# A decoder layer with retrieved experts on one core: a ninth slot in the gather ring, and fixed places for the next tile's work

## The chip, the cores and the metric

The kernel runs on 1 core of one Trainium2 chip. The metric is the time on the device in microseconds (us), the median of several executions. Before the change it is 1750.55 us (three runs, 1748.62 to 1754.4 us).

## The reference, cut to what matters

512 tokens of width 1024 go through one layer in float32: a short gated convolution beside a sparse attention, one output projection, and then a channel mixer that retrieves experts. The mixer is most of the time:

```
q = (xt @ wq).reshape(t, 8, 2, 128)                       # 8 heads, two halves of a key each
sc = einsum('thcd,hcnd->thcn', q, subkeys)                # 128 scores for each half
sv, si = top_k(sc, 16)
cand = sv[:, :, 0, :, None] + sv[:, :, 1, None, :]        # 256 candidates a head
best, bi = top_k(cand, 16)
eidx = i1 * 128 + i2                                      # 128 experts a token
gate = softmax(best)
h = einsum('td,tkd->tk', x, u[eidx])                      # u: 16384 x 1024
out = einsum('tk,tkd->td', gate * gelu(h), v[eidx])       # v: 16384 x 1024
```

The attention has a compressed branch, a selected branch and a window branch. At this length the last two see every causal key, so both are dense causal attention over 8 heads of width 64. Each token's mixer needs the output of its attention, its norm and its own top-k before its experts can be fetched.

## The kernel before, in words

**Tiles, gathers and the ring.** The tokens are four tiles of 128. Each tile needs 128 x 128 expert rows. u and v lie side by side in memory (`uv`, 8 KB a row), and one indirect DMA of GpSimd fetches 128 rows, 1 MB: 128 gathers a tile, 512 in all. A gather takes one expert for each of 128 (token, pass) places, so its rows belong to 32 tokens in four blocks. It lands in one of the `RING` = 8 slots of `ring`, 1 MB each. Gather n may be issued when gather n - 8 has been used (semaphore `v_used`), and the first of a pass of 32 waits for its indices (`idx_ready`). A tile has four passes of 32 gathers, and each pass needs two heads of top-k.

**What is done with a gather.** TensorE spreads the tokens' activations over the partitions (`spread_x`, two matmuls with the selection matrix `sel` from ScalarE, into one of two PSUM buffers, `turn` and `att_ps`). VectorE multiplies the u half of the slot by it and sums (`gather_work`, "the dot" below). After every fourth dot (a group, `GRP` = 4) VectorE and ScalarE compute the gelu (`gelu`: four small instructions, with a tanh on ScalarE between), and TensorE adds the four v halves into `acc` (`values_out`, "the v sum"), which frees the four slots one by one. TensorE has issued `spread_x` of gather n + 2 before dot n + 1, and the v sum of a group stands at the start of the next group, ahead of that `spread_x`.

**Front work.** All that a tile needs ahead of its first gather (attention, output projection, norm, the query projections `pq`, the key scores `ps`, top-k) is "front work". For tile 0 it runs alone, ahead of the gathers (`first_plan`, `AHEAD`). For tile t + 1 it is laid into the 128 places between the gathers of tile t, and goes on into its own first gathers (`later_plan`, 256 places, put into `INSIDE` by `schedule`). A place is the point in each engine's program just behind the work for one gather. At place g an engine does its gather work, then the front steps listed there, in order. Nothing but these lists and semaphores sets the order; every engine runs its list in order and a step that waits holds what stands behind it.

Before, the plan of a later tile begins at place 34 (`SHADOW`). Compressed attention takes 5 places, then one head every two places (16 heads: 8 for each of two branches), the norms and projection 10, then one query head every 9 places from place 84, and one top-k step every 3 places from place 88. The three top-k steps of a head are `keys` (top 16 of two lists of 128), `cand` (top 16 of 256), and `place` with `gates` (indices and gates). After every second head `q_turn` on TensorE turns the indices and `q_out` on VectorE copies them out, both at the same place. Steps therefore stand behind any of the four dots of a group. For tile 0, the rest of its own top-k is laid one step every two places from place 1.

**At the edge of two tiles** the operand `xcat` of `spread_x` changes. `x2_hi` (ScalarE, place 126) waits for the last `spread_x` of the old tile, `x2_lo` (VectorE, place 127) follows, and `spread_x` of the new tile's first gather waits for it. On TensorE that `spread_x` stands ahead of the old tile's last v sum. At places 1 and 2 of the new tile VectorE does `finish` (adds `acc`) and `final_norm` of the old one.

**Weights.** The 16 half-heads of `wq` (512 KB each) go through `stream`, which has `WQ_SLOTS` = 6 slots. `wq_plan` lets even tiles take the heads upward and odd tiles downward, so that what the slots still hold at the edge is not loaded again: 16 loads for the first tile, 10 for each later one. SyncE issues these loads, the loads of `xh` (the residual rows) and the stores, in one order.

Of the kernel before, what the change touches and what calls it, by code (L numbers as in the profile page):

```python
# [34 lines left out]
HEADS, GROUPS, HD = 8, 2, 64  # L35
# [7 lines left out]
PH = 8  # L43
# [3 lines left out]
EPS = 1e-6  # L47
NEG = -1e30
GELU_C = float(np.sqrt(2.0 / np.pi))
RING = 8  # L50
GRP = 4
PASSES = PH // 2
PER = KTOT // PASSES
# [1 line left out]
NQ = PASSES * GPP  # L55
# [1 line left out]
ZG = 3  # L57
SELS = 3
SLOTS = 4
WQ_SLOTS = 6  # L60
KEYS = 2


# [9 lines left out]
NBH = len(BRANCH_HEADS)  # L73
# [129 lines left out]


FIRST_PS = 5
SHADOW = 34


def later_plan():

    plan, put = plan_of(2 * NQ)
    at = SHADOW
    put(at, "pe", "cmp_scores")
    put(at + 1, "dve", "cmp_shift")
    put(at + 1, "act", "cmp_exp")
    put(at + 2, "pe", "cmp_turn")
    put(at + 2, "act", "cmp_turned")  # L220
    put(at + 2, "dve", "cmp_coef")
    put(at + 3, "pe", "cmp_values")
    put(at + 4, "dve", "cmp_out")
    for n in range(NBH + 2):
        gap = at + 5 + 2 * n
        if n >= 1 and n - 1 < NBH:
            put(gap, "pe", "turn", n - 1)
            put(gap, "act", "turned", n - 1)
            put(gap + 1, "pe", "values", n - 1)
            put(gap + 1, "act", "value_out", n - 1)  # L230
        if n < NBH:
            put(gap, "pe", "scores", n)
            put(gap + 1, "dve", "max", n)
            put(gap + 1, "act", "exp", n)
        if n in (HEADS, NBH):
            put(gap + 2, "dve", "branch", n // HEADS - 1)
    at += 5 + 2 * NBH + 3
    put(at, "dve", "att_norm")
    for half in range(2):
        put(at + half, "pe", "yc", half)  # L240
        put(at + 1 + half, "dve", "add_yc", half)
        put(at + 4 + half, "pe", "ya", half)
        put(at + 5 + half, "dve", "add_ya", half)
        put(at + 7 + half, "pe", "x2_turn", half)
        put(at + 8 + half, "act", "x2_turned", half)
    put(at + 2, "pe", "att_turn")
    put(at + 3, "dve", "att_turned")
    put(at + 7, "dve", "norm2")
    put(at + 9, "dve", "x2_scale")
    at += 10  # L250
    for h in range(PH):
        put(at + 9 * h, "pe", "pq", h, 0)
        put(at + 9 * h + 1, "pe", "pq", h, 1)
        put(at + 9 * h + 2, "act", "pq_out", h)
        put(at + 9 * h + 2, "pe", "ps", h)
        put(at + 9 * h + 3, "act", "ps_out", h)
    for n in range(3 * PH):
        put_topk(put, n, at + 4 + 3 * n)
    put(NQ - 2, "act", "x2_hi")
    put(NQ - 1, "dve", "x2_lo")  # L260
    return plan


# [18 lines left out]
def schedule():  # L282


    first, plan = first_plan(), later_plan()
    conv_plan(first)
    engines = ("pe", "act", "dve")
    ahead = [{e: [(0, s) for s in gap[e]] for e in engines} for gap in first]
    inside = [[{e: [] for e in engines} for _ in range(NQ)] for _ in range(TILES)]
    rest, put = plan_of(NQ)  # L290
    for h in range(FIRST_PS, PH):
        at = 6 * (h - FIRST_PS)
        put(at, "pe", "pq", h, 0)
        put(at + 1, "pe", "pq", h, 1)
        put(at + 2, "act", "pq_out", h)
        put(at + 2, "pe", "ps", h)
        put(at + 4, "act", "ps_out", h)
    for n in range(9, 3 * PH):
        put_topk(put, n, 1 + 2 * (n - 9))
    for t in range(1, TILES):  # L300
        inside[t][1]["dve"].append((t - 1, ("finish",)))
        inside[t][2]["dve"].append((t - 1, ("final_norm",)))
    for g, gap in enumerate(rest):
        for e in engines:
            inside[0][g][e] += [(0, s) for s in gap[e]]
    for t in range(1, TILES):
        for at, gap in enumerate(plan):
            for e in engines:
                if gap[e]:
                    inside[t - 1 + at // NQ][at % NQ][e] += [(t, s) for s in gap[e]]  # L310
    return ahead, inside
# [47 lines left out]
def layer(nc, A, out):  # L359
    WIDE, TURN, wq = wide_order(), turn_order(), wq_plan()  # L360
    with ExitStack() as ctx:
        where = {}

        def sb(name, shape, dt=F32):
            where[name] = -(-nc.sbuf_base // 32) * 32
            return ctx.enter_context(nc.sbuf_tensor(name, shape, dt))
# [5 lines left out]
        def sem(name):  # L372
# [4 lines left out]
        wide = ctx.enter_context(nc.psum_tensor("wide", [P, 2, 512], F32))  # L377
        turn = ctx.enter_context(nc.psum_tensor("turn", [P, 2, 512], F32))
# [97 lines left out]
        xn = [over("xn_hi", [P, DC, SEQ], "ring", 8192), over("xn_lo", [P, DC, SEQ], "w_out_sb", CC * D)]  # L476

        w_parts = [[over(f"w_{part}{k}", [P, D], host, (at + i) * D) for i, part in enumerate(("hi", "lo"))]
                   for k, (host, at) in enumerate((("stream", SLOTS), ("xh", 0), ("xcat", 0)))]
# [226 lines left out]
        def _(act):  # L706
# [115 lines left out]
            def step(t, name, i=0):  # L822
# [23 lines left out]
                elif name == "value_out":  # L846
# [6 lines left out]
                    nc.scalar.activation(atmp[:, h * HD:(h + 1) * HD], wide[:, use % 2, 0:HD],  # L853
                                         ACT.Copy).then_inc(wide_free[use % 2], 1)
                elif name == "x2_hi":
                    act.wait_ge(x2_scaled, t + 1)
# [377 lines left out]
        def _(dve):  # L1234
# [159 lines left out]
            def branch_out(t, b):  # L1394

                if t:
                    use = WIDE[("o", t, HEADS * (b + 1) - 1)]
                    wait_read(dve, wide_free, use)
                    of = atmp[:]
# [321 lines left out]
```

## Time and profile before

| | |
|---|---|
| median of the runs shown | 1750.55 us |
| the profiled execution's own time | 1760.19 us |
| its span, first to last instruction | 1758.5 us |
| busy: TensorE, VectorE, ScalarE, GpSimd | 1258.2, 1178.3, 374.3, 495.6 us |
| first and last gather issued | 231.1 and 1732.0 us |
| bytes of the gathers, of all | 536.90 and 592.43 MB |
| mean granted TensorE clock | 0.811 of 2.4 GHz |

How to read it: up to 231 us the first tile is prepared; from there to the end the gathers run. Busy time of an engine is the sum over its instructions. The DMA share of a stretch is the mean busy share of the core's 16 DMA engines in it, so 1 less the share, times the stretch, is the time in which they stood still. The GB/s are what they moved.

### The profile page before, as it was taken

How to read it: one execution, taken by the hardware profiler on the slowest of the kernel's cores; microseconds unless marked ns; L12 is line 12 of the kernel's file. 1: busy time of each engine (PE TensorE's matmuls, PEld its weight loads, DVE VectorE, ACT ScalarE, POOL GpSimd, SP SyncE). 2: the span in 40 equal slices, each digit the busy share in tenths (PEclk: the TensorE clock that was granted, in tenths of full speed). 3: DMA queues.
4: the chain of work that ended last, by engine and by line, in shares of the span. 5: the costliest groups of instructions: out<-in, count | busy, mean ns of one | idle time of the engine just before them, and what ended most of it. 6: DMA issues, size and time to landing. Idle time of an engine off the chain costs nothing.

```text
span 1758.5 us, 18875 instructions
## 1 busy us (share of the span) xinstructions
PE 1258.2 (72%) x6076; PEld 667.4 (38%) x6076; DVE 1178.3 (67%) x3216; ACT 374.3 (21%) x1109; POOL 495.6 (28%) x539
## 2 busy tenths in 40 slices
PE   6999856677876647688867567888766566666664
PEld 5778643233333324244424233344333333112121
DVE  4235689866667777776778678676677787555555
ACT  4224111123111121133111211243111211111110
POOL 0000022333333323242323233333323233333331
PEclk9999977787987878698888687798977777676666
DMA  7350587999899989999799889998899889999996
GB/s 245 99 178 25 205 333 299 351 391 381 315 382 393 393 318 375 374 407 367 303 403 388 362 315 377 362 404 348 326 408 403 322 339 367 389 396 391 395 387 260
DMA packets 89009, 592.43 MB, mean 337 GB/s; under 512 B 10449, under 2 KB 11089, under 8 KB 22993
## 3 DMA queue, kind: packets, MB, share of 16 engines
q0 software_dynamic: 73728, 536.90, 76.8%
q1 hardware_dynamic: 15184, 54.33, 8.6%
q8 instruction: 50, 0.82, 0.2%
q14 instruction: 47, 0.38, 0.1%
HBM read 588.05 MB, written 2.10 MB: 336 GB/s over the span
## 4 chain that ended last, share of the span: by engine, by line
PE 37%; DMA 28%; DVE 21%; issue 7%; POOL 6%; ACT 1%; SPq 0%; POOLq 0%; DVEq 0%; ACTq 0%
DMA ring<-uv_dram,idxq 28%; PE acc L1195 11%; DVE ring L1601 8%; POOL ring L697 6%; PE att_ps L1212 4%; PE acc L949 4%; PE wide L1164 4%; PE wide L1144 3%; PE turn L1212 3%; PE wide L949 3%; PE wide L1049 2%; DVE bi L1435 1%; DVE best L1431 1%; PE wide L998 1%; DVE cand L1433 1%
## 5 line engine op out<-in xcount | busy, mean ns | idle before, releaser
L697 POOL DMA_INDIRECT ring<-uv_dram,idxq x512 | 487.1, 951 | 1064.1 <-PE acc L1195 896.8
L1601 DVE CUSTOM_DVE_ANT_0 ring<-ring,turn 128x1024 f32<-128x1024 f32 x256 | 312.2, 1219 | 157.0 <-DMA ring<-uv_dram,idxq 132.0
L1601 DVE CUSTOM_DVE_ANT_0 ring<-ring,att_ps 128x1024 f32<-128x1024 f32 x256 | 311.8, 1218 | 144.3 <-DMA ring<-uv_dram,idxq 139.9
L1212 PE MATMUL att_ps<-xcat,sel 128*128 128x512 f32 x512 | 228.5, 534 | 236.4 <-DVE ph L1601 235.0
L1212 PE MATMUL turn<-xcat,sel 128*128 128x512 f32 x512 | 220.2, 516 | 213.8 <-DVE ph L1601 176.3
L1195 PE MATMUL acc<-ring 128*32 128x512 f32 x2048 | 348.7, 815 | 7.3 <-DVE ring L1619 7.2
L885 ACT ACTIVATE sel<-block_cols,one_row 128x128 fp32r<-128x128 f32 x512 | 198.2, 395 | 355.8 <-PE turn L1212 250.8
L1212 PEld LDWEIGHTS turn<-xcat,sel 128*128 128x128 f32 x512 | 90.6, 222 | 413.7 <-DVE ph L1601 282.6
L1212 PEld LDWEIGHTS att_ps<-xcat,sel 128*128 128x128 f32 x512 | 97.6, 232 | 310.9 <-DVE ph L1601 304.2
L1164 PEld LDWEIGHTS wide<-probs,stream 128*128 128x128 f32 x1024 | 144.1, 219 | 7.5 <-issue 1.1
L1195 PEld LDWEIGHTS acc<-ring 128*32 128x32 f32 x2048 | 66.4, 137 | 206.5 <-issue 157.3
L1164 PE MATMUL wide<-probs,stream 128*128 128x128 f32 x1024 | 143.3, 301 | 0.9 <-ACT probs L844 0.9
L900 ACT ACTIVATE pt<-pt 128x4 f32<-128x4 f32 x128 | 26.3, 205 | 372.9 <-DVE pt L1611 372.4
L1295 DVE TENSOR_TENSOR w_lo<-stream,w_hi 128x1024 fp32r<-128x1024 f32 x22 | 26.8, 1221 | 44.8 <-ACT w_hi L727 44.6
L1049 PE MATMUL wide<-kT,qT 64*128 64x128 f32 (+3 forms) x128 | 54.6, 537 | 0.0
L1619 DVE SCALAR_TENSOR_TENSOR ring<-pt,pg 128x16 f32<-128x16 f32 x128 | 24.1, 189 | 33.8 <-DVE pg L1612 33.3
L1063 PEld LDWEIGHTS wide<-vtok,probsT 128*128 128x128 f32 x288 | 41.7, 200 | 4.6
L1601 DVE DVE_READ_ACCUMULATOR2_ANT ph<- 128x1 f32 x512 | 42.3, 83 | 0.0
L1415 DVE TENSOR_TENSOR wide<-wide,causal 128x128 f32<-128x128 f32 x64 | 18.9, 296 | 33.5 <-PE wide L1049 33.5
L874 ACT ACTIVATE bexp<-bdiff 128x16 f32<-128x16 f32 x32 | 6.9, 216 | 161.7 <-DVE bdiff L1454 161.7
L853 ACT ACTIVATE atmp<-wide 128x64 f32<-128x64 f32 x48 | 10.8, 224 | 136.9 <-PE wide L1063 136.9
L1063 PE MATMUL wide<-vtok,probsT 128*128 128x64 f32 x288 | 39.2, 274 | 0.0
(233 smaller groups left out, 1385.9 us busy)
## 6 DMA issues: line engine op xcount, KB each, us to landing
stream<-wq_dram SPq DMA_DIRECT2D x46, 512.0 KB, 8.7
stream<-wpack_dram SPq DMA_DIRECT2D x30, 512.0 KB, 4.3
ring<-uv_dram,idxq POOLq DMA_INDIRECT x512, 9.8
w_out_sb<-w_out_dram SPq DMA_DIRECT2D x2, 2048.0 KB, 8.1
ring<-x_dram SPq DMA_DIRECT2D x4, 512.0 KB, 6.5
xh<-x_dram SPq DMA_DIRECT2D x4, 512.0 KB, 7.1
out_dram<-xn SPq DMA_DIRECT2D x4, 512.0 KB, 8.4
subk<-subk_dram SPq DMA_DIRECT2D x1, 1024.0 KB, 9.0
```

The source lines that it names most:

```text
L697: nc.gpsimd.indirect_dma_start(out=ring[:, n % RING, :], out_offset=None, in_=A["uv"], in_offset=bass.IndirectOffsetOnAxis(ap=idxq[:, r, q ...
L885: nc.scalar.activation(sel[:, n % SELS, :], block_cols[:, :, :].rearrange("p b k -> p (b k)"), ACT.Copy, scale=one_row[:, j % 2, i:i + 1]) ...
L900: nc.scalar.activation(z, z, ACT.Tanh, scale=GELU_C).then_inc(tanh_ready, 1)
L949: ins = nc.tensor.matmul(banks[:, use % 2, :], w[a][:, c, :], xn[b][:, c, :], start=(c == 0 and (a, b) == parts[0]), stop=(c == DC - 1 and ...
L1049: nc.tensor.matmul(wide[:, use % 2, 0:(t + 1) * P], qT[rows, j, t * P:(t + 1) * P], kT[rows, b, 0:(t + 1) * P], start=True, stop=True).the ...
L1063: ins = nc.tensor.matmul(to, probsT[:, n % 2, kb * P:(kb + 1) * P], vtok[:, kb, b, (h // HPG) * HD:(h // HPG + 1) * HD], start=(kb == 0), ...
L1144: ins = nc.tensor.matmul(wide[:, use % 2, :], lhs, w_out[:, c + CC * (name == "ya"), i * 512:(i + 1) * 512], start=(c == 0), stop=(c == CC ...
L1164: ins = nc.tensor.matmul(wide[:, use % 2, a * P:(a + 1) * P], w[:, c, :], xT2[:, c * P:(c + 1) * P], start=(c == 0 and p == 0), stop=(c == ...
L1195: ins = nc.tensor.matmul(acc[32 * j:32 * j + 32, half, :], zbuf[:, at:at + 32], ring[:, n % RING, D + half * 512:D + (half + 1) * 512], st ...
L1212: ins = nc.tensor.matmul(xb[n % 2][:, half, :], sel[:, n % SELS, :], xcat[:, j // 2, half * 512:(half + 1) * 512], start=True, stop=True)
L1295: v.tensor_tensor(w_parts[m % NSP][1][:], stream[:, n % SLOTS, :], w_parts[m % NSP][0][:], ALU.subtract).then_inc(w_lo, 1)
L1601: v.tensor_tensor_reduce(ring[:, s, 0:D], ring[:, s, 0:D], xb[n % 2][:, :, :].rearrange("p a d -> p (a d)"), 1.0, 0.0, ALU.mult, ALU.add, ...
```

## The change

Three things. The ring has 9 slots, and `stream` has 4. The later tiles' front work begins at group 6 (`SHADOW` counts groups now) and each engine has a place for it: VectorE at the last place of a group only, so behind the gelu; TensorE at places 0 to 2, so behind the v sum; attention takes two heads a group. `q_out` stands one place behind `q_turn`, and both a group behind `place`. And the attention's head outputs (`value_out`) go to the first half of `xn2` (`att_o`) instead of `atmp`, so they no longer wait for the previous tile's `place` (which uses `atmp`), but from tile 2 on for the store of tile t - 2.

```diff
-RING = 8
+RING = 9
-WQ_SLOTS = 6
+WQ_SLOTS = 4
-def put_topk(put, n, gap):
+def put_topk(put, n, gap, turn=1, out=1):
-            put(gap + 1, "pe", "q_turn", h // 2)
-            put(gap + 1, "dve", "q_out", h // 2)
+            put(gap + turn, "pe", "q_turn", h // 2)
+            put(gap + out, "dve", "q_out", h // 2)
-SHADOW = 34
+SHADOW = 6
     (later_plan)
+    put(NQ - 2, "act", "x2_hi")
+    put(NQ - 1, "dve", "x2_lo")          # were the last lines: now ahead of top-k at that place
+    def pe(group, gap, *step):  put(GRP * group + gap, "pe", *step)
+    def act(group, gap, *step): put(GRP * group + gap, "act", *step)
+    def dve(group, *step):      put(GRP * group + GRP - 1, "dve", *step)
+    pe(at, 2, "cmp_scores"); dve(at, "cmp_shift"); act(at, 3, "cmp_exp")
+    pe(at + 1, 0, "cmp_turn"); act(at + 1, 0, "cmp_turned"); dve(at, "cmp_coef")
+    pe(at + 1, 1, "cmp_values"); dve(at + 1, "cmp_out")
+    at += 2
+    for k in range(pairs):               # pairs = 8
+        for n in (2 * k, 2 * k + 1):
+            dve(at + k, "max", n); act(at + k, 3, "exp", n)
+            pe(at + k + 1, 0, "turn", n); act(at + k + 1, 0, "turned", n)
+        for n in (2 * k, 2 * k + 1):
+            pe(at + k + 1, 1, "values", n); act(at + k + 1, 1, "value_out", n)
+        if k in (pairs // 2 - 1, pairs - 1):
+            dve(at + k + 1, "branch", k // (pairs // 2))
+    (scores of pair k: pe, group at + k, place 2)
+    at += pairs
+    dve(at + 1, "att_norm"); pe(at + 2, 0, "att_turn"); dve(at + 2, "att_turned")
+    for half in range(2):
+        pe(at + half, 2, "yc", half); dve(at + half, "add_yc", half)
+        pe(at + 3 + half, 1, "ya", half); dve(at + 3 + half, "add_ya", half)
+        pe(at + 4 + half, 0 if half else 2, "x2_turn", half)
+        act(at + 4 + half, 1 if half else 3, "x2_turned", half)
+    dve(at + 4, "norm2"); dve(at + 5, "x2_scale")
+    at += 6
+    for h in range(PH):
+        group = at + max(0, 3 * (h - 1)) + (h == 1)
+        group += group == NQ // GRP - 1
+        pe(group, 0, "pq", h, 0); pe(group, 1, "pq", h, 1); act(group, 1, "pq_out", h)
+        pe(group, 2, "ps", h); act(group, 2, "ps_out", h)
+    for n in range(3 * PH):
+        put_topk(put, n, GRP * (at + n) + GRP - 1, GRP, GRP + 1)
     (schedule: the rest of tile 0's own heads)
-        at = 6 * (h - FIRST_PS)
+    for h, group in zip(range(FIRST_PS, PH), (2, 5, 8)):    # at = GRP * group
-        put_topk(put, n, 1 + 2 * (n - 9))
+        put_topk(put, n, GRP * (n - 9) + GRP - 1, GRP, GRP + 1)
-        inside[t][1]["dve"].append((t - 1, ("finish",)))
-        inside[t][2]["dve"].append((t - 1, ("final_norm",)))
+        inside[t][2]["dve"].append((t - 1, ("finish",)))
+        inside[t][3]["dve"].append((t - 1, ("final_norm",)))
     (scalar: value_out; vector: branch_out reads att_o)
+        att_o = xn2[:, 0:512]
-                        act.wait_ge(place_ready, t * PH)
+                        if t >= 2:
+                            act.wait_ge(out_done, 16 * (t - 1))
```

In the new plan of a later tile, counted in groups of its 64: compressed attention 6 and 7, attention 8 to 16, projection and norm 16 to 21, query heads at 22, 23, 25, 28, 32, 34, 37 and 40, one top-k step in each of 22 to 45. Groups 32 and up are its own gathers. The diff also moves the split weights' parts (`w_parts`) from the two dropped slots into the ninth ring slot, which is free until the first gathers.

## Rows read from the trace of the kernel before

**Rows 1.** The page, DMA queues: packets, MB, share of 16 engines' span.
```profile
q0 software_dynamic: 73728, 536.90, 76.8%
q1 hardware_dynamic: 15184, 54.33, 8.6%
```

**Rows 2.** Stretches: length, PE, PEld, DVE, ACT, POOL busy (count), PEclk, DMA share, GB/s.
```profile
231.00:1739.00 1508.00, 1048.14 (x4990) 504.16 (x4990) 1055.83 (x2923) 304.64 (x967) 487.07 (x512) 0.79 0.93 368
...
231.00:329.00 98.00, 62.24 (x312) 33.51 (x312) 85.43 (x296) 16.93 (x59) 30.53 (x32) 0.72 0.86 344
...
600.00:646.00 46.00, 25.86 (x165) 15.62 (x161) 36.11 (x108) 9.73 (x24) 12.22 (x12) 0.77 0.82 323
646.00:725.00 79.00, 52.52 (x274) 25.59 (x275) 61.04 (x183) 13.47 (x45) 26.43 (x29) 0.76 0.91 362
725.00:822.00 97.00, 80.81 (x389) 40.10 (x389) 65.00 (x149) 30.77 (x101) 33.65 (x37) 0.88 0.96 385
822.00:875.00 53.00, 42.78 (x168) 20.01 (x167) 35.80 (x88) 10.37 (x32) 15.55 (x17) 0.84 0.85 334
875.00:982.00 107.00, 70.85 (x375) 37.07 (x374) 80.04 (x249) 18.20 (x61) 34.09 (x36) 0.78 0.99 395
...
1516.00:1728.00 212.00, 138.29 (x481) 43.52 (x479) 109.07 (x238) 34.05 (x100) 74.96 (x80) 0.70 0.98 391
```

**Rows 3.** Waits: engine and line, for whom, us in total, times, longest.
```profile
POOL ring L697 <- PE acc L1195: 896.8, 126, 15.0
...
DVE idxq L1484 <- PE wide L1127: 38.0, 16, 4.8
```

**Rows 4.** Timeline, VectorE, tile 1's groups 2 to 4: start, us, what.
```profile
649.90 0.19 DVE L1619 SCALAR_TENSOR_TENSOR ring<-pt,pg 128x16 f32<-128x16 f32 x1 [0.24 <-DVE pg L1612]
...
653.21 0.42 DVE L1446 TENSOR_TENSOR cand<-sv 128x256 f32<-128x256 f32 x1
...
656.32 1.22 DVE L1601 CUSTOM_DVE_ANT_0 ring<-ring,att_ps 128x1024 f32<-128x1024 f32 x1
657.46 0.09 DVE L1601 DVE_READ_ACCUMULATOR2_ANT ph<- 128x1 f32 x1
...
660.95 0.08 DVE L1601 DVE_READ_ACCUMULATOR2_ANT ph<- 128x1 f32 x1
...
661.75 0.19 DVE L1619 SCALAR_TENSOR_TENSOR ring<-pt,pg 128x16 f32<-128x16 f32 x1 [0.24 <-DVE pg L1612]
661.85 0.17 DVE L1458 CAST sif<-si 128x32 f32<-128x32 uint32 x1
...
665.15 1.21 DVE L1601 CUSTOM_DVE_ANT_0 ring<-ring,turn 128x1024 f32<-128x1024 f32 x1
```

**Rows 5.** Timeline, GpSimd: the first issue after that group's v sum.
```profile
652.32 0.94 POOL L697 DMA_INDIRECT ring<-uv_dram,idxq  x1 [1.43 <-PE acc L1195]
```

**Rows 6.** Line 697: time from issue of a gather to its landing.
```profile
DMA to landing us min/median/max: 5.4/9.8/15.8
```

**Rows 7.** Timeline at the edge of tiles 0 and 1: VectorE, then TensorE.
```profile
619.16 0.42 DVE L1446 TENSOR_TENSOR cand<-sv 128x256 f32<-128x256 f32 x1
...
623.64 1.22 DVE L1577 TENSOR_TENSOR xcat<-xn,xcat 64x1024 fp32r<-64x1024 f32 x1
...
632.01 1.22 DVE L1636 CUSTOM_DVE_ANT_0 xn<-xh 128x1024 f32<-128x1024 f32 x1
...
636.37 0.17 DVE L1458 CAST sif<-si 128x32 f32<-128x32 uint32 x1
...
641.61 0.19 DVE L1619 SCALAR_TENSOR_TENSOR ring<-pt,pg 128x16 f32<-128x16 f32 x1 [0.24 <-DVE pg L1612]
...
626.92 2.47 PE L1195 MATMUL acc<-ring 128*32 128x512 f32 x16
```

**Rows 8.** Groups by line: busy us, mean ns of one, and idle before.
```profile
L1418 DVE TENSOR_REDUCE nmax<-wide 128x1 f32<-128x128 f32 (+3 forms) x64 | 31.4, 491 | 2.2
L1415 DVE TENSOR_TENSOR wide<-wide,causal 128x128 f32<-128x128 f32 x64 | 18.9, 296 | 33.5 <-PE wide L1049 33.5
```

More of the change, by code:

```diff
@@ L205 @@
 FIRST_PS = 5
-SHADOW = 34
+SHADOW = 6
 def later_plan():
     plan, put = plan_of(2 * NQ)
[L215 to L258, printed above, removed]
@@ L259, in later_plan, with pe, act, dve @@
     put(NQ - 2, "act", "x2_hi")
     put(NQ - 1, "dve", "x2_lo")
+    at = SHADOW
+    def pe(group, gap, *step):
+        put(GRP * group + gap, "pe", *step)
+    def act(group, gap, *step):
+        put(GRP * group + gap, "act", *step)
+    def dve(group, *step):
+        put(GRP * group + GRP - 1, "dve", *step)
+    pe(at, 2, "cmp_scores")
+    dve(at, "cmp_shift")
+    act(at, 3, "cmp_exp")
+    pe(at + 1, 0, "cmp_turn")
+    act(at + 1, 0, "cmp_turned")
+    dve(at, "cmp_coef")
+    pe(at + 1, 1, "cmp_values")
@@ new lines, in later_plan @@
+    dve(at + 1, "cmp_out")
+    at += 2
+    pairs = NBH // 2
+    for k in range(pairs):
+        two = (2 * k, 2 * k + 1)
+        for n in two:
+            dve(at + k, "max", n)
+            act(at + k, 3, "exp", n)
+            pe(at + k + 1, 0, "turn", n)
+            act(at + k + 1, 0, "turned", n)
+        for n in two:
+            pe(at + k + 1, 1, "values", n)
+            act(at + k + 1, 1, "value_out", n)
+        if k in (pairs // 2 - 1, pairs - 1):
+            dve(at + k + 1, "branch", k // (pairs // 2))
@@ new lines, in later_plan @@
+    for k in range(pairs):
+        for n in (2 * k, 2 * k + 1):
+            pe(at + k, 2, "scores", n)
+    at += pairs
+    dve(at + 1, "att_norm")
+    pe(at + 2, 0, "att_turn")
+    dve(at + 2, "att_turned")
+    for half in range(2):
+        pe(at + half, 2, "yc", half)
+        dve(at + half, "add_yc", half)
+        pe(at + 3 + half, 1, "ya", half)
+        dve(at + 3 + half, "add_ya", half)
+        pe(at + 4 + half, 0 if half else 2, "x2_turn", half)
+        act(at + 4 + half, 1 if half else 3, "x2_turned", half)
@@ L261, in later_plan @@
+    dve(at + 4, "norm2")
+    dve(at + 5, "x2_scale")
+    at += 6
+    for h in range(PH):
+        group = at + max(0, 3 * (h - 1)) + (h == 1)
+        group += group == NQ // GRP - 1
+        pe(group, 0, "pq", h, 0)
+        pe(group, 1, "pq", h, 1)
+        act(group, 1, "pq_out", h)
+        pe(group, 2, "ps", h)
+        act(group, 2, "ps_out", h)
+    for n in range(3 * PH):
+        put_topk(put, n, GRP * (at + n) + GRP - 1, GRP, GRP + 1)
     return plan
@@ L290, in schedule @@
     rest, put = plan_of(NQ)
-    for h in range(FIRST_PS, PH):
-        at = 6 * (h - FIRST_PS)
+    for h, group in zip(range(FIRST_PS, PH), (2, 5, 8)):
+        at = GRP * group
         put(at, "pe", "pq", h, 0)
         put(at + 1, "pe", "pq", h, 1)
-        put(at + 2, "act", "pq_out", h)
+        put(at + 1, "act", "pq_out", h)
         put(at + 2, "pe", "ps", h)
-        put(at + 4, "act", "ps_out", h)
+        put(at + 2, "act", "ps_out", h)
     for n in range(9, 3 * PH):
-        put_topk(put, n, 1 + 2 * (n - 9))
+        put_topk(put, n, GRP * (n - 9) + GRP - 1, GRP, GRP + 1)
     for t in range(1, TILES):
-        inside[t][1]["dve"].append((t - 1, ("finish",)))
-        inside[t][2]["dve"].append((t - 1, ("final_norm",)))
+        inside[t][2]["dve"].append((t - 1, ("finish",)))
+        inside[t][3]["dve"].append((t - 1, ("final_norm",)))
     for g, gap in enumerate(rest):
@@ L478, in layer @@
         w_parts = [[over(f"w_{part}{k}", [P, D], host, (at + i) * D) for i, part in enumerate(("hi", "lo"))]
-                   for k, (host, at) in enumerate((("stream", SLOTS), ("xh", 0), ("xcat", 0)))]
+                   for k, (host, at) in enumerate((("ring", 16), ("xh", 0), ("xcat", 0)))]
         wg = flat[:, 7808:8000]
@@ L850, in step @@
                     if i % HEADS == 0:
-                        act.wait_ge(place_ready, t * PH)
                         act.wait_ge(att_free, 2 * t + b)
-                    nc.scalar.activation(atmp[:, h * HD:(h + 1) * HD], wide[:, use % 2, 0:HD],
+                        if t >= 2:
+                            act.wait_ge(out_done, 16 * (t - 1))
+                    nc.scalar.activation(att_o[:, h * HD:(h + 1) * HD], wide[:, use % 2, 0:HD],
                                          ACT.Copy).then_inc(wide_free[use % 2], 1)
@@ L1398, in branch_out @@
                     wait_read(dve, wide_free, use)
-                    of = atmp[:]
+                    of = att_o
                 else:
```

## The prediction

> **What bounds the kernel now.** I read the DMA queues first. The gathers' packets alone take 76.8% of 16 engines' span and all other loads 8.6% [rows 1]; in the stretch of the gathers, 231 to 1739 us, the DMA engines are busy 0.93 of the time [rows 2]. No other engine comes near: VectorE 1056 and TensorE 1048 of 1508 us [rows 2]. So the floor is the transfer, and what can be won is the standing time of the DMA engines, 0.07 x 1508 = 106 us.
>
> Next I cut that stretch by what the front work is doing. Standing time is (1 - share) x length [rows 2]: start 0.14 x 98 = 13.7 us; the edge of two tiles 0.18 x 46 = 8.3; the top-k behind it 0.09 x 79 = 7.1; attention 0.04 x 97 = 3.9; projection and norms 0.15 x 53 = 8.0; the top-k ahead of the next edge 0.01 x 107 = 1.1; the tail without front work 0.02 x 212 = 4.2. The middle five come three times: 3 x 28.4 = 85, with start and tail 103, which agrees with 106. The edges (25), the top-k behind them (21) and the norms (24) hold most of it.
>
> Why it stands still: the waits say that GpSimd waited for the v sum 126 times, once for nearly every group, 896.8 us in all [rows 3]. That is mostly the normal state of a full ring. A slack decides whether it costs. From the last landing of a group: dot and read-out 1.2 us (656.32 to 657.5), gelu 0.9 (661.03 to 661.94) [rows 4], v sum until the first slot is free and issued 2.2 (z at 650.09, issue at 652.32) [rows 4, 5], and from issue to first data at least 5.4 less one transfer of 2.65 (212 us for 80 gathers [rows 2]) = 2.8 [rows 6]. Sum 7.1 us. The other four slots keep the DMA engines at work for 4 x 2.65 = 10.6 us. So a group may come 3.5 us late without loss; what is later is lost.
>
> And it comes late: a top-k step is 3.1 us (cand, 653.21 to 656.32) or 3.3 (place and gates, 661.85 to 665.15) [rows 4], and before the change it may stand between a dot and the gelu, where it delays all four slots. One every three places is 1.33 a group: 4 dots x 1.14 + 0.9 + 0.1 + 1.33 x 3.2 = 9.8 us of 10.6.
>
> **The change, part by part.**
>
> *Ninth slot.* The slack grows by one transfer, from 3.5 to 6.1 us. That acts at every place.
>
> *VectorE behind the gelu.* The front step no longer lies between the last landing and the gelu; it delays the next group's first dot only, and there are 10.6 us for 5.6 us of dots and gelu plus one step of at most 3.3. In the groups with top-k alone this is 8.9 us of 10.6: no loss beyond the tail's 2%. The rate is also lower, 1 step a group instead of 1.33 (for tile 0, 1 instead of 2: 12 us of work a group before, more than 10.6, which is the start's loss). `q_out` no longer waits for `q_turn`: 38.0 us of VectorE idle over 16 times goes [rows 3]. I cost the start at 6 us (before the first data 5, and 1), from 13.7, and the top-k behind an edge at 2 each, from 7.1.
>
> *The edge.* Before, a cand stood between the old tile's last gelu and `x2_lo`: the two take 619.16 to 624.86, of which 3.2 are the cand's [rows 7]. Now `x2_lo` is first, so the next tile's first `spread_x` comes 3.2 us earlier, and with it the old tile's last v sum, which stands behind it on TensorE (626.92 [rows 7]). `final_norm` (632.01 to 636.37 = 4.4 us) and the `place` behind it stood among the first group's dots; both are now behind its gelu. From the old tile's last gelu to the new tile's first I count 2.5 for `x2_lo`, 2.5 to 3.1 for keys, and 7.5 for four dots with `finish` and a query half on TensorE between: 13 us, against 22.5 before (619.2 to 641.7 [rows 7]). The next group has `final_norm` 4.4, cand 3.1 and 5.6: 13.1 us, late by 2.5, inside the slack. I take 2 us an edge, from 8.3; below 0, above 5, if the slack is not yet back after the 13 us.
>
> *Projection and norms.* Every step had its partner one place away, so VectorE waited for TensorE in the middle of a group. Now TensorE has place 1 or 2 and VectorE the last. The longest lump is `add_ya` with `norm2`, by my count of its instructions 5.4 us (an estimate), which makes 11.0 us of one group. I take 1.5, from 8.0 (0 to 4).
>
> *Attention.* Here the change brings something new: it begins earlier (group 8) while the current tile's top-k runs until group 13. A pair of heads costs VectorE 2 x (0.49 + 0.30) = 1.6 us on average, 2 for the longest rows [rows 8], with a step of 3.2 and 5.6: 10.4 to 10.8 us, the DMA's own pace. TensorE's pair stands behind `spread_x` of the third gather, which waits for the first dot, which waits for the lump: lump 5.1 + dot 1.1 + spread 0.8 + transposes 1.5 + spread 0.8 + dot 1.1 + gelu 0.9 = 11.3 us (spread and transposes read from the same timelines, my estimates at the fast clock). Six groups at 0.7 over, 4 us less what the slack takes, and as much again for what follows: I take 5 us a tile, from 3.9. Lower bound 1 (the tail's 2%), upper bound 15, if six groups take 13.1 us, as the group behind an edge does by my count. PE was busy 81 of 97 us there before [rows 2], so there is little to spare.
>
> *Smaller `stream`.* Each of three tiles loads 12 halves instead of 10, and the last loads of tile 0 and one of `xh` slip past 231 us: 9 x 0.524 MB at 395 GB/s [rows 2] = 11.9 us of DMA time, all of it on the path, since the DMA is the bound. Below: 8 (only the six). That a query head waits for its weights I cost at 0: between two uses of a slot lie at least three groups, some 32 us. Only ahead of the first gathers there is but one head's work between them; if it waits there, I allow 1 to 3 us once. On SyncE the store of tile t - 2 and the loads of `xh` now stand behind loads that wait for head 5 of the tile (place 8, before head 4, ahead of the tile): later, but needed only at places 37 and 64. GpSimd's queue keeps its order.
>
> *`att_o`.* Takes away a wait which the earlier start would have hit; its own wait is for a store issued some 25 places before. On ScalarE the picks of `sel` and the tanh stand behind it, and TensorE's spreads and VectorE's gelu wait for those, so a wait here would stop everything; with 25 places of 2.65 us I cost it at 0.
>
> **The sum.** Standing time after: start 6, edges 3 x 2, top-k behind 3 x 2, attention 3 x 5, norms 3 x 1.5, top-k ahead 3, tail 4: 45 us, from 106. That is -61, more loads +12, which makes -49; the ninth slot in the tail and the quiet groups gives perhaps 3 of its 2%. -52 on the span 1758.5 = 1706.5, with the launch's 1.7 around it 1708. The profiled execution was 1760.19 and the median of the runs 1750.55, a ratio of 0.9945; so 1708 x 0.9945 = 1699. I forecast 1698 us.
>
> A mean of 368 GB/s over the whole stretch looks like a ceiling, but 107 us with front work ran at 395, at a share of 0.99 [rows 2]. The Trainium skill, page "DMA: Bandwidth & Descriptors", section Specifications, gives about 358 GB/s as memory's limit per core. By that rule the idle time could not be filled; the 395 GB/s here contradict it as a limit in this kernel; what a ceiling would cost is rival C.
>
> **The rivals.**
>
> *A, part of the gain (25%): attention with top-k is the new bound.* Mechanism as above, with the clock at its lower level. For it: every front group of TensorE now waits for a dot behind a lump, and the mean clock in such stretches is 0.76 to 0.88 [rows 2]. Against: 6.1 us of slack. At 12.2 us in 24 attention groups, 38 us instead of 15, and 1 us more in each of 24 groups with a query head, 24: not all lost, about 30 more. 1728 us.
>
> *B, slower (5%): the same chain at 13 us or more.* Its place is TensorE's order "v sum, spread, pair, spread, pair, spread, scores, spread", each spread waiting for a dot. It decides from where 48 groups take on average 1.1 us more than I cost (52 / 48): so 12.4 us in all of them. At 13.5 it is 1698 + 48 x 2.2, less 3 x 6 of slack = 1785.
>
> *C, no gain (3%): 368 GB/s is a ceiling.* Then 4.7 MB more take 12.8 us more: 1763. Against it 395 GB/s over 107 us and 391 over 212 [rows 2].
>
> *D, all idle time goes (10%):* 1% instead of 2 to 3%: standing time 20 instead of 45: 1673 us. For it: the top-k ahead of an edge already has 0.99.
>
> *E, it doesn't do what it says (1%):* a late index pass or late weights hold the ring. The indices of a pass are out three groups before their need, so no: about 1750.
>
> **Numbers.** My forecast with its own range 1682 to 1712 has 56%, D below it 10%, A above 25%, B, C, E 9%. The range 1672 to 1730 leaves out B, C, E and a little of D and A. About 0.3% (5 us) can be told from no change: faster 0.91, same 0.01, slower 0.08.
>
> **What would show it.** DMA share of the gather stretch about 0.97 and 385 GB/s or more; at the edges 0.95, at the norms 0.97. The first issue at 231 us unchanged. The count of `wq` loads 52. Time of VectorE waiting at `idxq` near 0. GpSimd still waiting for the v sum at almost every group. Wrong would be: attention groups (8 to 15 of tiles 0 to 2) with a share below 0.9, or VectorE waiting for `spread_x` tens of times with 1 us or more: then A or B.

## The result: 1656 us, 0.945 of before, and the profile after

The changed kernel takes 1655.8 us (median of 4 runs, 1651.8 to 1660.1) against 1752.5 for the kernel before beside it: 0.945, 95% interval 0.9415 to 0.9485. The forecast was 1698 with a range from 1672: the direction held, the gain was 97 us instead of 52. The profiled execution took 1653.2 us with a span of 1651.4, that of before 1758.5.

The page of the kernel after, DMA queues, columns as in [rows 1]:
```profile
q0 software_dynamic: 73728, 536.90, 79.3%
q1 hardware_dynamic: 16048, 57.48, 9.5%
```
The same 73,728 gather packets took 0.793 x 1651.4 = 1310 us, before 0.768 x 1758.5 = 1351 us. So 41 us went from time in which the DMA engines count as busy. The forecast had held that time fixed.

Stretches of the kernel after, columns as in [rows 2]: the whole gather stretch; then a quiet top-k stretch of tile 0; tile 1's first two groups, its groups 2 to 8, attention (8 to 17), projection and norms (17 to 21) and the rest; tile 2's attention; the tail:
```profile
230.00:1632.00 1402.00, 1012.77 (x4990) 488.90 (x4990) 1047.65 (x2919) 304.49 (x967) 482.96 (x512) 0.80 0.98 400
450.00:559.00 109.00, 75.08 (x419) 39.74 (x418) 78.80 (x227) 19.42 (x63) 37.69 (x41) 0.89 1.01 421
571.00:596.00 25.00, 16.36 (x70) 7.32 (x71) 20.19 (x55) 5.76 (x11) 7.37 (x8) 0.59 0.88 356
596.00:664.00 68.00, 46.84 (x248) 22.15 (x247) 52.66 (x158) 12.75 (x42) 23.58 (x26) 0.80 0.99 409
664.00:767.00 103.00, 76.36 (x464) 44.84 (x464) 87.38 (x249) 33.16 (x112) 33.41 (x37) 0.90 0.92 375
767.00:804.00 37.00, 31.46 (x140) 14.02 (x137) 27.59 (x64) 9.00 (x29) 15.19 (x17) 0.91 1.00 409
804.00:914.00 110.00, 77.67 (x421) 39.12 (x419) 78.59 (x229) 19.43 (x63) 37.66 (x41) 0.87 1.01 422
1020.00:1134.00 114.00, 89.22 (x504) 54.08 (x504) 89.77 (x249) 35.90 (x111) 34.30 (x37) 0.84 0.86 337
1416.00:1616.00 200.00, 137.46 (x498) 43.20 (x498) 124.11 (x298) 34.76 (x105) 74.68 (x81) 0.72 1.01 417
```
The reader is to see two things. The quiet stretches and the tail now run at 417 to 422 GB/s, where the kernel before had 391 to 395 at a share of 0.98 to 0.99 [rows 2]: between these two the share differs by 0.02 to 0.03, the rate by 7%. And the only long stretches clearly below are attention, at 337 to 375 GB/s (tile 0's: 105 us, share 0.92, 369 GB/s). Standing time by the share is 0.02 x 1402 = 28 us, from 106.

Waits of the kernel after (engine, line, for whom: us in total, times, longest):
```profile
POOL ring L714 <- PE acc L1213: 787.0, 125, 14.7
DVE ring L1637 <- issue: 54.8, 30, 2.5
DVE wide L1433 <- PE wide L1067: 16.8, 11, 4.6
PE wide L1143 <- ACT probs L825: 13.3, 6, 3.3
```
GpSimd still waits for the v sum at nearly every group, as in [rows 3]. VectorE's wait at `idxq` (38.0 us in [rows 3]) is gone: 0.6 us. Two are new. Line 1637 is the gelu's last operation; 30 times it waits for a tanh that stands behind another step on ScalarE, mostly `ps_out`, at times `value_out` or `x2_hi`. Line 1143 is `q_turn`, which stands ahead of the v sum on TensorE and waits there for an exp behind VectorE's lump. That one in tile 2's attention, TensorE and then GpSimd:
```profile
1048.12 0.74 PE L1230 MATMUL att_ps<-xcat,sel 128*128 128x512 f32 x2
1052.03 0.31 PE L1143 MATMUL wide<-ident,idxp 128*32 128x32 f32 x7 [3.16 <-ACT probs L825]
...
1052.24 2.84 PE L1213 MATMUL acc<-ring 128*32 128x512 f32 x16
...
1055.26 0.94 POOL L714 DMA_INDIRECT ring<-uv_dram,idxq  x1 [14.71 <-PE acc L1213]
```
The gelu of this group had written z at 1047.7; its v sum could have begun at 1048.9 and began at 1052.2.

At the edge of tiles 0 and 1, VectorE of the kernel after:
```profile
584.05 0.19 DVE L1637 SCALAR_TENSOR_TENSOR ring<-pt,pg 128x16 f32<-128x16 f32 x1 [1.27 <-issue]
584.26 1.22 DVE L1594 TENSOR_TENSOR xcat<-xn,xcat 64x1024 fp32r<-64x1024 f32 x1
...
594.40 1.28 DVE L1645 TENSOR_TENSOR xh<-xh,acc 128x512 f32<-128x512 f32 x2
...
599.36 0.19 DVE L1637 SCALAR_TENSOR_TENSOR ring<-pt,pg 128x16 f32<-128x16 f32 x1 [1.93 <-issue]
599.45 1.22 DVE L1654 CUSTOM_DVE_ANT_0 xn<-xh 128x1024 f32<-128x1024 f32 x1
```
`x2_lo` stands right behind the old gelu and `final_norm` behind the new one, as read from the plan. From gelu to gelu it is 15.3 us, where 22.5 stood before [rows 7] and 13 were forecast; 1.93 of the difference is a wait for the tanh.

### The profile page after: what moved, and what is told of

Its sections match the earlier page's. It is cut to its first block, busy times and chain, and to the rows that moved or that the text cites. A ratio compares the mean times of both kernels' runs of the same rounds, so it can differ in the third digit from the quotient of the medians.

```text
span 1651.4 us, 18894 instructions
## 1 busy us (share of the span) xinstructions
PE 1220.9 (74%) x6076; PEld 649.6 (39%) x6076; DVE 1170.4 (71%) x3216; ACT 373.8 (23%) x1109; POOL 491.9 (30%) x539
## 3 DMA queue, kind: packets, MB, share of 16 engines
q0 software_dynamic: 73728, 536.90, 79.3%
## 4 chain that ended last, share of the span: by engine, by line
PE 35%; DMA 27%; DVE 21%; issue 10%; POOL 4%; ACT 2%; SPq 0%; POOLq 0%; DVEq 0%; ACTq 0%
DMA ring<-uv_dram,idxq 27%; PE acc L1213 7%; DVE ring L1619 6%; PE wide L1182 5%; POOL ring L714 4%; PE acc L967 4%; PE turn L1230 4%; PE att_ps L1230 3%; PE wide L967 3%; PE wide L1081 2%; PE wide L1162 2%; PE wide L948 1%; DVE atmp L1481 1%; DVE atmp L1483 1%; DVE ij L1485 1%
## 5 line engine op out<-in xcount | busy, mean ns | idle before, releaser
L1230 PE MATMUL turn<-xcat,sel 128*128 128x512 f32 x512 | 225.7, 528 | 252.7 <-DVE ph L1619 225.2
L1213 PE MATMUL acc<-ring 128*32 128x512 f32 x2048 | 341.7, 799 | 22.7 <-DVE ring L1637 22.5
L903 ACT ACTIVATE sel<-block_cols,one_row 128x128 fp32r<-128x128 f32 x512 | 193.7, 394 | 314.2 <-PE turn L1230 231.6
L1182 PEld LDWEIGHTS wide<-probs,stream 128*128 128x128 f32 x1024 | 132.7, 204 | 6.4 <-issue 1.1
L1182 PE MATMUL wide<-probs,stream 128*128 128x128 f32 x1024 | 132.8, 287 | 0.9 <-ACT probs L861 0.9
L1637 DVE SCALAR_TENSOR_TENSOR ring<-pt,pg 128x16 f32<-128x16 f32 x128 | 24.2, 189 | 85.1 <-issue 54.8
L728 ACT ACTIVATE probsT<-wide 128x256 f32<-128x256 f32 x32 | 12.3, 383 | 235.9 <-PE wide L1182 235.9
L825 ACT ACTIVATE probs<-wide,nmax 128x128 f32<-128x128 f32 (+3 forms) x64 | 33.7, 527 | 78.2 <-DVE nmax L1436 75.9
L967 PE MATMUL acc<-xn_hi,w_hi 128*128 128x512 f32 x96 | 39.0, 406 | 0.0
L967 PE MATMUL acc<-xn_hi,w_lo 128*128 128x512 f32 x96 | 37.6, 392 | 0.0
```

The costliest lines, as they stand in the source:

```text
L825: nc.scalar.activation(probs[:, n % 2, 0:keys], wide[:, use % 2, 0:keys], ACT.Exp, bias=nmax[:, n:n + 1], accum_out=sums[:, b, h:h + 1]).t ...
L903: nc.scalar.activation(sel[:, n % SELS, :], block_cols[:, :, :].rearrange("p b k -> p (b k)"), ACT.Copy, scale=one_row[:, j % 2, i:i + 1]) ...
L967: ins = nc.tensor.matmul(banks[:, use % 2, :], w[a][:, c, :], xn[b][:, c, :], start=(c == 0 and (a, b) == parts[0]), stop=(c == DC - 1 and ...
L1182: ins = nc.tensor.matmul(wide[:, use % 2, a * P:(a + 1) * P], w[:, c, :], xT2[:, c * P:(c + 1) * P], start=(c == 0 and p == 0), stop=(c == ...
L1213: ins = nc.tensor.matmul(acc[32 * j:32 * j + 32, half, :], zbuf[:, at:at + 32], ring[:, n % RING, D + half * 512:D + (half + 1) * 512], st ...
L1230: ins = nc.tensor.matmul(xb[n % 2][:, half, :], sel[:, n % SELS, :], xcat[:, j // 2, half * 512:(half + 1) * 512], start=True, stop=True)
```

## The experiments

Ratios are to the kernel before, run beside each kernel (1752 to 1756 us); a difference in us between two kernels is that of their ratios times 1752. A "stretch" is cut at the issues of the same groups in all kernels, save where its count is given.

**Which part gives what: four kernels.** `new8` is the changed plan with the ring at 8 slots (the memory of nine kept, `stream` at 4), `new7` the same with 7, `old9` the plan of before with nine slots and the small `stream`, `new8w6` the changed plan with the old ring and the old `stream`.
```diff
 new8, new7:            old9 (on the kernel before):   new8w6:
-RING = 9               -RING = 8                      -RING = 9
+RING = 8  (or 7)       +RING = 9                      +RING = 8
                        -WQ_SLOTS = 6                  -WQ_SLOTS = 4
                        +WQ_SLOTS = 4                  +WQ_SLOTS = 6
```


> The changed kernel with the ring's modulo at 8 (the memory of nine stays reserved), stream at 4 slots. Theory 'depth' (the ninth slot lets the DMA engines move more bytes a second even where they were hardly ever idle): the tail without front work falls from 417 GB/s to 391 GB/s, as before the change, and the kernel loses about half the gain: 1700 us (1690 to 1712). Rival 'places' (the plan did it; the slot is only cover): tail stays at 410 GB/s or more, 1670 us at most.

> The same with modulo 7, a third point. 'Depth': the tail falls once more, to about 360 GB/s, and the time rises by 60 us or more over modulo 8, to 1765 or above. 'Places': under 20 us more than modulo 8.

> The kernel before with nine slots and stream at 4 slots, its own plan of places kept. 'Depth': tail at 415 GB/s as in the changed kernel; time about 1700 us (1690 to 1715), though the norm stage and the edges keep part of their standing time. 'Places': 1735 us or more.

> The changed plan with 8 ring slots and 6 stream slots, so the change without its ninth slot and without its six more weight loads. Against new8 it tells what the loads cost: my prediction's term says 8 to 12 us less than new8. If a load is hidden wherever the DMA engines stand anyway, under 4 us less.

Measured: `new8` 1708.3 us, 0.971 [0.966, 0.976]; `new7` 1854.0, 1.057 [1.052, 1.061]; `old9` 1681.4, 0.958 [0.953, 0.962]; `new8w6` 1693.3, 0.962 [0.958, 0.966]. The first three went the way of theory 'depth'; `old9` gained more than it allowed (1690 to 1715). So the plan alone brings 66 us at eight slots, but only 22 (0.958 to 0.945) where there are nine; the ninth slot with its small `stream` brings 74 under the old plan and, `stream` being small in both, 46 (0.971 to 0.945) under the new one. The small `stream` costs 15 us (0.962 to 0.971, intervals that touch; 12 forecast). The two parts don't add (66 and 74 alone, 97 together), as if both filled the same gap. With seven slots the changed plan is slower than the kernel before.

The tail has no front work. Stretches of it, with seven slots (73 gathers, so shorter than the others), eight, and nine under the old plan (20 groups of four gathers each):
```profile
1578.00:1794.00 216.00, 131.53 (x452) 41.49 (x452) 111.58 (x266) 31.24 (x93) 69.09 (x74) 0.64 0.91 353
```
```profile
1463.00:1678.00 215.00, 138.95 (x500) 44.02 (x496) 122.95 (x291) 34.59 (x104) 75.09 (x80) 0.71 0.99 393
```
```profile
1440.00:1643.00 203.00, 137.29 (x483) 44.87 (x482) 111.52 (x242) 34.37 (x101) 74.97 (x81) 0.71 1.01 420
```
353, 393, 420 GB/s for gathers of the same kind. From eight to nine slots the share goes from 0.99 to 1.01, the rate from 393 to 420.

**Is it how late the slots come back, or how many there are?** `rel8` tried to give two slots of a group back earlier, `light8` and `light9` shorten what stands between the landing and the release: they leave out three quarters of each dot and half of nearly every v sum, so they no longer compute the layer.
```diff
 rel8 (on new8), values_out:
-for half in range(2):
-    for j in range(GRP):
+for half, j in ((0,0), (0,1), (1,0), (1,1), (0,2), (0,3), (1,2), (1,3)):
 light8 (on new8), light9 (on the changed kernel):
-v.tensor_tensor_reduce(ring[:, s, 0:D], ring[:, s, 0:D], xb[n % 2][:, :, :]...
+v.tensor_tensor_reduce(ring[:, s, 0:256], ring[:, s, 0:256], xb[n % 2][:, 0, 0:256],
-for half in range(2):
+for half in ((0, 1) if ends else (1,)):    # ends: first or last group of a tile
```


> new8 (modulo 8) with the v sum's eight matmuls in another order: both halves of slots 0 and 1 first, then of 2 and 3, so that slot 0 is free after 3 matmuls instead of 5 and slot 1 after 4 instead of 6; same work. Theory 'depth' says what counts is how many gathers wait in the DMA queues, so an earlier release does what part of a slot does: 0.4 to 0.8 us of a 2.6 us slot, a fifth of the 52 us between 8 and 9: 1700 us (1694 to 1704), tail at 396 to 400 GB/s instead of 393. Rival, that eight slots have some fixed rate (by their addresses or their number): tail stays at 393, time 1708.

> The changed plan with a ring of 8 slots (as in new8), but each place's work is cut: the dot reads 256 of a row's 1024 columns, and the v sum leaves out its half 0 in all groups but the first and last of a tile. So from a group's last landing to the first slot given back there is less by about 0.8 us on VectorE and 1.8 us on TensorE; the bytes gathered and the number of slots are unchanged. Theory 'late release' (the 8 slots are too slow because they come back too late): the tail of 20 groups goes from 393 GB/s to that of nine slots, 415 to 421, some 203 us instead of 215. Rival 'count' (so many gathers on the road at once, whenever they are given back, move 393 GB/s): the tail stays within 3 GB/s of 393. With front work the stretches get shorter in any case; whole time 1610 to 1660 by the first, 1660 to 1690 by the rival.

> The same cut of the dot and the v sum with nine slots. It asks whether 417 to 421 GB/s is the chip's own ceiling for this gather: if so, the tail stays at 417 to 422 GB/s (about 201 us) although the slots come back 2.6 us sooner, and 512 gathers plus the other loads at 421 GB/s give 1420 us less the start, so a whole time of about 1630. If the rate still rises with the time that slots lie ready, as it did from 7 to 8 to 9 slots, the tail goes over 428 GB/s (under 197 us).

`rel8`: 1712.9 us, 0.976, no gain. Its edit did not bring the release forward, and so it decides nothing: the first issue came 4.38 us after the v sum's first matmul (1599.11 and 1603.49), in `new8` 4.32 us (1599.52 and 1603.84), in both 0.76 us behind the v sum's end. `rel8`, then `new8`:
```profile
1599.11 3.62 PE L1214 MATMUL acc<-ring 128*32 128x512 f32 x16
1603.49 0.94 POOL L715 DMA_INDIRECT ring<-uv_dram,idxq  x1 [5.91 <-PE acc L1214]
```
```profile
1599.52 3.56 PE L1214 MATMUL acc<-ring 128*32 128x512 f32 x16
1603.84 0.94 POOL L715 DMA_INDIRECT ring<-uv_dram,idxq  x1 [7.01 <-PE acc L1214]
```
The starts of the sixteen matmul instructions show why. In a v sum of `rel8` at the higher clock level they begin in four packs of four, at 0, 0.45, 0.88 and 1.31 us, each pack within 0.04 us, though one instruction lasts 0.59 us or more. So the four `j` run side by side, and all four slots come free together at the end, whatever the order. The Trainium skill, page "TensorEngine Tiling (Array Packing)", section Key Properties, says that different tiles of the array can run their matmuls in parallel. Each `j` writes 32 partitions of its own here, and the trace agrees.

`light8`: 1640.8 us, 0.936. Its tail, and that of `light9` (1621.2 us, 0.925):
```profile
1407.00:1611.00 204.00, 124.45 (x341) 41.50 (x338) 59.85 (x297) 35.14 (x106) 74.97 (x80) 0.60 1.01 417
```
```profile
1384.00:1585.00 201.00, 127.16 (x334) 42.47 (x334) 60.05 (x296) 34.45 (x104) 74.92 (x80) 0.55 1.01 419
```
Eight slots reach the rate of nine, 417 GB/s, once they come back about 2.4 us sooner (0.8 of a dot; z to first issue 4.1 us in `new8`, 2.5 in `light8`, medians over the tail). That is about one transfer, what a ninth slot gives. "Late release" is shown, the rival "count" falls. That the lighter reading of the slots itself sped up the transfers is not needed for it: `old9` reads them in full and has 420. And with nine slots and the same cut the rate stays at 419, so some 420 GB/s is the ceiling of this gather stream. The Trainium skill, page "HBM Reference", section "Specifications (TRN2)", has about 425 GB/s for a core that streams alone, bounded by its DMA engines. The trace agrees with the figure (417 to 422 GB/s); what bounds it no run here shows.

**Is it the place behind the gelu?** `mid9` puts the top-k step just ahead of the group's last dot. The same edit moves `q_turn` to place 2, so that it no longer stands directly ahead of the v sum, and `q_out` to place 3, as in `qt9` below.
```diff
-put_topk(put, n, GRP * (at + n) + GRP - 1, GRP, GRP + 1)
+put_topk(put, n, GRP * (at + n) + GRP - 2, GRP, GRP + 1)    # tile 0's own steps alike
```


> The changed kernel with the top-k steps one place earlier: behind the third dot of a group, so ahead of the last dot and the gelu. If the place behind the gelu is what the plan gains by, each of some 87 steps of 3.2 us delays the freeing of four slots again: 1672 us or more. If nine slots hide a step wherever it stands, and the plan gained by its lower rate and by the edges and norms: within 5 us of the changed kernel (1651 to 1661).

1645.6 us, 0.939 [0.934, 0.944]: not slower than the changed kernel, by the medians 10 us faster, though the intervals overlap. Against `qt9`, which differs in the place of the top-k step alone, it is the same (0.940). So with nine slots the place behind the gelu, to which the forecast gave much of the front work's gain, gains nothing in the whole time; with eight it was not tried. Groups 2 to 8 of tile 1 take 70 us instead of 68, its attention 94 instead of 103:
```profile
596.00:666.00 70.00, 47.99 (x257) 23.00 (x255) 53.89 (x161) 12.49 (x41) 23.18 (x25) 0.76 0.98 395
666.00:760.00 94.00, 72.74 (x449) 40.25 (x450) 84.89 (x239) 33.82 (x112) 34.29 (x36) 0.93 1.00 403
```

**What is late in attention?** `one9` goes back to one head at a time, its scores at odd places; `fast9` ends the tile's top-k ahead of attention (four steps in three groups); `both9` has both. `qt9` puts `q_turn` at place 2 and `q_out` at place 3 of the step's own group, out of the v sum's way; `psl9` puts `ps_out` behind the tanh; `best1` is `mid9` with the top-k one group later and `ps_out` as in `psl9`; `qp9` is `qt9` with `psl9`.
```diff
 one9:  for k in range(pairs): ...  ->  for n in range(NBH + 2): gap = GRP * at + 2 * n + 1 ...
 fast9: -GRP * (at + n)       +GRP * (at + 3 * n // 4)        # and the query heads earlier
 qt9:   -put_topk(put, n, GRP * (at + n) + GRP - 1, GRP, GRP + 1)
        +put_topk(put, n, GRP * (at + n) + GRP - 1, GRP - 1, GRP)
 psl9:  -act(group, 2, "ps_out", h)      +act(group, 3, "ps_out", h)
```


> The changed kernel with attention laid as before the change, one head every two places (scores at place 33, VectorE's maximum one place behind), still beside the top-k. The attention stretches of the changed kernel took 105, 103 and 114 us for 36 gathers, those of the old plan with nine slots 96, 97 and 97. Theory 'pair' (lump, dot, spread, two heads' transposes, spread, dot in series on TensorE): most of that comes back, 1636 us (1628 to 1643). Theory 'load' (VectorE has attention and top-k in the same groups, whatever their places): under 5 us, 1651 or more.

> The changed kernel with top-k at three steps in four groups' worth of places less: 4 steps in 3 groups, so that it ends at group 7 and no longer meets the attention; pairs of heads kept. 'Load': 1636 us (1628 to 1643). 'Pair': attention still above 100 us each, 1650 or more, and the top-k stretches may lose a few us.

> Both edits. 'Pair': as one9, within 4 us. 'Load': as fast9, within 4 us. If each takes half of it, about 1630 us, the fastest of all here. A floor: every gather stretch at 419 GB/s and a share of 1.0 would give 1396 - 28 = 1368 us of gathers, a time of 1628.

> The changed kernel with q_turn at place 2 of the group behind `place` instead of place 3, and q_out at place 3 (behind the gelu and the top-k). In the changed kernel q_turn stands directly ahead of the v sum and waited 3.2 us for an exp, which waited for VectorE's lump, once in each attention stretch, and 1.1 to 1.4 us once more. Theory 'queue' (front steps whose data come from behind the gelu block the v sum): 5 to 10 us less than 1656. If nine slots cover it: within 4 us.

> The changed kernel with ps_out at ScalarE's place 3 instead of 2, so behind the tanh. In the changed kernel 30 gelus waited 1.0 to 2.5 us, 54.8 us in all, for a tanh that stood behind another ScalarE step, mostly ps_out. 'Queue': that idle time falls below 15 us and the kernel gains 5 to 12 us. If the ring covers 2 us: under 4 us gained.

> Top-k at place 2 of the group behind (so that its key scores are there), q_turn at place 2 and q_out at place 3 of the next, ps_out behind the tanh. mid9 took 1646 us with the first of these alone and some waits for key scores. Expected 1638 us (1632 to 1646), with attention stretches of 98 us or less for 36 gathers. If mid9's gain came only from splitting VectorE's lump, no better than mid9: 1646.

> The changed kernel with both small moves that each took about 8 us off: q_turn at place 2 with q_out at place 3, and ps_out at place 3 behind the tanh. If they act on different waits, 15 us less than the changed kernel: 1641. If both only relieve the same attention groups, 8 again: 1648.

- `one9` 1687.9 us, 0.962, some 30 slower than the changed kernel; its attention takes 109, 117 and 128 us. Theory 'pair', with 1636 us, fell, and neither theory had named a loss. Half the lump in twice the places is worse; what grew with it is VectorE's wait for scores ahead of a maximum:
```profile
DVE wide L1431 <- PE wide L1065: 75.7, 38, 5.7
```
In the changed kernel the same wait is 16.8 us, 11 times. That these 59 us are the whole cause is not shown.
- `fast9` 1662.2, 0.949: attention 104, 93 and 96 us (29 less in three), but groups 2 to 8 take 71 to 73 instead of 68 and the quiet groups 113 instead of 109 (tile 0): in all nothing won. `both9` 1681.9, 0.960.
- `qt9` 1648.8, 0.940; `psl9` 1647.9, 0.940; `qp9` 1646.1, 0.939 [0.935, 0.943]. `q_turn` waits for no exp in `qt9`, and in `psl9` the wait at line 1637 falls from 54.8 us to 23.4, where below 15 was expected:
```profile
DVE ring L1637 <- issue: 23.4, 19, 2.5
```
By the ratios the two gain 8 and 9 us, and 10 together. The intervals of all three touch that of the changed kernel (0.9415 to 0.9485), so a small gain is likely and its size open. The likely reading, not shown, is that the same groups are late, and once the one wait is gone the next stands there. `best1` 1653.5, 0.942, was to take 1638 and is not better than `mid9`.

**The combination.** `mixp9` has the top-k at place 2 only where attention runs, and elsewhere behind the gelu with `q_turn` and `q_out` one place earlier, and `ps_out` at place 3.
```diff
+late = at + n < 40
-put_topk(put, n, GRP * (at + n) + GRP - 1, GRP, GRP + 1)
+put_topk(put, n, GRP * (at + n) + GRP - 2 + late, GRP - late, GRP + 1 - late)
```


> The changed kernel with ps_out at place 3, and the top-k step at place 2 (ahead of the group's last dot) only in groups 8 and later of a tile, where attention runs, elsewhere at place 3 with q_turn and q_out one place earlier. The kernel with all steps at place 2 had attention stretches of 99, 94 and 98 us instead of 105, 103 and 114, but 70 instead of 67.5 in groups 2 to 8. If both are kept: 31 less in attention, less what the next groups take back, against 1656: 1632 to 1640. If the gain in attention is only shifted to the groups behind it, 1646 as with all steps at place 2.

1629.6 us (1625.8 to 1632.4), 0.930 [0.927, 0.934]: 26 us below the changed kernel, the intervals apart. Its stretches, groups 2 to 8 of tile 1, then attention of tiles 1 and 2:
```profile
590.00:657.00 67.00, 46.77 (x248) 22.27 (x246) 52.51 (x157) 12.86 (x42) 23.46 (x26) 0.80 1.01 409
657.00:754.00 97.00, 76.01 (x466) 44.95 (x464) 86.87 (x245) 33.55 (x111) 33.86 (x37) 0.91 0.97 395
...
1004.00:1104.00 100.00, 78.52 (x501) 47.45 (x501) 88.76 (x245) 35.81 (x109) 33.62 (x36) 0.93 0.96 387
```
Attention 101, 97 and 100 us instead of 105, 103 and 114, 24 of the 26 us, and no loss of more than 3 us in a stretch elsewhere.

## Why the prediction was wrong, by its own steps

*The floor.* This step failed, and with it the time. "So the floor is the transfer, and what can be won is the standing time", 106 us: the share was read as time at full rate, and 2.65 us a gather, taken from the tail, was used as the transfer's own. But in that tail the slots already came back too late. At 421 GB/s a gather takes 2.49 us. By bytes, the stretch of before moved 368 GB/s x 1508 us = 555 MB, 1318 us at 421: 190 us could be won, not 106. After, 400 x 1402 = 561 MB, 1332 us: 70 are left. The full rate was to be seen in the trace of before, while the first eight gathers, issued ahead of all use, came in; a stretch of it:
```profile
245.00:252.00 7.00, 6.65 (x47) 4.26 (x45) 5.39 (x17) 0.77 (x3) 0.09 (x1) 0.94 1.01 422
```
Rival C, a ceiling at 368, fell as argued, but the 395 GB/s held against it was no ceiling either.

*Ninth slot.* "From 3.5 to 6.1 us of slack", worth "perhaps 3" in tail and quiet groups. The mechanism was right and its size was not: the tail alone went from 215 us (`new8`) to 200, and the ninth slot is worth 46 us under the new plan. The slack of 3.5 us was too large by its third term, "v sum until the first slot is free and issued 2.2", read from a single group. In the tail of before it is 4.0 us in the median (3.5 to 4.2), as here, with z written at 1595.52:
```profile
1595.33 0.19 DVE L1619 SCALAR_TENSOR_TENSOR ring<-pt,pg 128x16 f32<-128x16 f32 x1 [0.24 <-DVE pg L1612]
1595.81 3.64 PE L1195 MATMUL acc<-ring 128*32 128x512 f32 x16
1599.70 0.94 POOL L697 DMA_INDIRECT ring<-uv_dram,idxq  x1 [5.23 <-PE acc L1195]
```
The v sum alone takes 3.64 us there, where the granted clock is 0.70, against 2.47 in [rows 7]. That leaves 1.7 us of slack, and not even this is free. In the tail of before the landings of a group come 2.48 us apart, but from a group's last to the next one's first it is 3.0 us on average (`new8` 3.2, the changed kernel and `old9` 2.5). Twenty such pauses of half a microsecond are 11 of the 12 us between 212 and 200. When the next group's first gather is issued, mostly two gathers are still on the road in before and `new8`, three in the changed kernel, `old9` and `light8`. Two last 5.0 us at the full rate, and from issue to landing it takes at least 5.4 [rows 6].

*VectorE behind the gelu.* Groups 2 to 8 went as forecast (share 0.99 in tile 1), but `mid9` shows that with nine slots the place is worth some 2 us in such a stretch and costs 9 in tile 1's attention. What the plan alone brings at eight slots, 66 us, was not separated: the place behind the gelu, the lower rate of steps, fewer partners one place apart and the edge are all in it.

*The edge.* The order of work was as read; 15.3 us instead of 13 from gelu to gelu, from a tanh wait not counted. By the share, the first two groups stand 0.12 x 25 = 3 us, where 2 were taken.

*Projection and norms.* 1.5 us forecast, about 0 found (shares 1.00 and 1.01), at 409 to 415 GB/s.

*Attention.* 5 us a tile forecast, with 15 as the upper end; found 0.08 x 105 = 8.4, 0.08 x 103 = 8.2 and 0.14 x 114 = 16: 33 us instead of 15. At 421 GB/s the three hold 47 of the 70 us left. Rival A's place was right, 38 was its price, and its sign, a share below 0.9, shows in tile 2. But its time, 1728, was built on the same wrong floor. The chain named there ("each spread waiting for a dot") is in part what is late; the two waits counted above, `q_turn` ahead of the v sum and the gelu behind `ps_out`, were not in it.

*Smaller `stream`.* 12 forecast, 15 measured, with an uncertainty of some 11; by the share the other loads' packets take 6 us more (0.095 x 1651.4 less 0.086 x 1758.5). 52 loads of `wq`, the first issue at 229.6 us and `att_o` at nothing were as said.

*The sum again.* Forecast span 1706.5. The transfers of the gathers took 41 us less; standing time was 28 instead of the 42 left in the sum, 14 less. 1706.5 - 55 = 1651.5, and the span is 1651.4. That the two meet so closely is luck: with the loads at 6 us instead of 12 it is 1646, and the shares have two digits, so the account closes within about 10 us.

## What to carry to other kernels

Read the floor of a transfer-bound kernel in GB/s, from the fastest short stretch in which enough transfers are on the road, and not from the share of busy time: bytes over that rate is what remains if nothing stands. Where the slots come back too late, a slot more and a way from landing to release that is one transfer shorter are worth the same, and they don't add once the ceiling is reached. Read the terms of a slack at several groups, at the clock of the stretch for which it is to hold. Front work had no single best place here: behind the last step of a group where groups were light, ahead of its last step beside attention.

## What the runs showed of the hardware

The DMA engines count as busy 0.98 to 0.99 of the time at 391 to 395 GB/s and 1.01 at 417 to 422, with packets of one size and the same source. A busy share near one thus does not say that enough transfers are on the road. The steps from seven to eight to nine slots of 1 MB were 353, 393 and 420 GB/s, with no gain beyond (419 in `light9`). The 7% between eight and nine lie where one group's landings end and the next one's begin, 3.0 to 3.2 us apart instead of 2.48. Why the DMA engines count as busy in part of that pause stays open.
